# Layer 1's shift in high and low parts on TensorE, the last two transform products between its tiles

### What does this kernel compute?

```python
for l in range(DEPTH):                      # DEPTH = 2, D_MODEL = 1024, SEQ = 1024, CTX_LEN = 256
    mod_x = jax.nn.silu(c) @ ada_w[l] + ada_b[l]          # (1, 3072)
    shift_x, scale_x, gate_x = jnp.split(mod_x[:, None, :], 3, axis=-1)
    hx = _rmsnorm(x, norm_g[l]) * (1 + scale_x) + shift_x
    mod_c = jax.nn.silu(c_ctx) @ ada_w[l] + ada_b[l]      # layer 1 only
    ...
    hc = _rmsnorm(ctx, norm_g[l]) * (1 + scale_c) + shift_c
    if even:                                # the first layer: mLSTM heads and a Fourier mixer
        qkv_x, gates_x, extra_x = _project_even(hx, win_even[e], ...)
        qkv_c, gates_c, extra_c = _project_even(hc, win_even[e], ...)
        ...
        y_b = _fourier_mix(u_b, fw) * jax.nn.silu(z_b)    # fft2 over tokens and channels, real part
```

### What was edited?

The shift part's eight tiles are split into a high part (ScalarE) and a low part (VectorE, written over the tile), silu(c) likewise into `c_high` and `c_both`, and the shift rows become four rows of which two pairs are added. The first transform products of latent tiles 6 and 7 stand between the shift's blocks, and their results are copied by ScalarE instead of VectorE and spilled by SyncE's queue. The loads of the last six shift tiles are issued ahead of those of the gates and the first K tile.

```diff
@@ rings
-            jobs_s += [("tr", i), ("dft", i)]
-        jobs_s[-1:] = [("tr", NCX + i) for i in range(NCC)] + [("dft", NCX - 1)]
+            jobs_s += [("tr", i)] + ([("dft", i)] if i < NCX - 2 else [])
+        jobs_s += [("tr", NCX + i) for i in range(NCC)] + [("dft", NCX - 2), ("dft", NCX - 1)]
@@ SyncE
             for n in range(KB, NB_ADA):
                 load_ada(n)
+            for n in range(NB_ADA, 2 * KB):
+                load_ada(n)
             for i in range(2):
                 sp.wait_ge(st1_spilled[i], 32)
             load(("gates",))
             for i in range(2, 4):
                 sp.wait_ge(st1_spilled[i], 32)
             load(("k", 2 * a))
-            for n in range(NB_ADA, 2 * KB):
-                load_ada(n)
-            spill(sp, NCX - 1)
+            for i in range(NCX - 2, NCX):
+                spill(sp, i)
@@ TensorE
+            def ada_split(n, rows):
+                k = n - KB
+                pe.wait_ge(ada_low, 2 + k)
+                for half in range(2):
+                    c = slice(half * 512, half * 512 + 512)
+                    pe.matmul(rows[0:4, half, :], c_both[:, :, k], ada_hi[k % NB_HI][:, c], start=(k == 0), stop=False)
+                    ins = pe.matmul(rows[0:4, half, :], c_high[:, :, k], ada_lo[n % NB_ADA][:, c], start=False,
+                                    stop=(k == KB - 1))
+                ins.then_inc(RA.done if k == KB - 1 else ada_used, 1)
...
-                if i < NCX - 1:
+                if i < NCX - 2:
                     first_product(i)
...
             for n in range(KB, 2 * KB):
-                if n == KB + 2:
+                if n == KB + 5:
                     pe.wait_ge(row_read, 1)
                     turn_rows(ps[3][:, 0, :], 2).then_inc(row_done, 1)
-                ada_block(n, pair_s)
-            first_product(NCX - 1)
+                ada_split(n, pair_s)
+                if n == KB:
+                    first_product(NCX - 2)
+                if n == KB + 2:
+                    first_product(NCX - 1)
...
-            turn_rows(pair[:, 0, :], 2).then_inc(RA.done, 1)
+            turn_rows(pair[:, 0, :], 4).then_inc(RA.done, 1)
@@ ScalarE
-                if i:
+                if 0 < i < NCX - 1:
                     spill(act, i - 1)
...
+            for dst in (c_high, c_both):
+                ins = act.activation(dst[:, 0:2, :], c_silu[:], ACT.Copy)
+            ins.then_inc(ada_high, 1)
             turned(NCX)
...
+            def ada_high_of(n):
+                k = n - KB
+                act.wait_ge(ada_landed[n % NB_ADA], 16 * (n // NB_ADA + 1))
+                if k >= NB_HI:
+                    act.wait_ge(ada_used, n - NB_HI + 1)
+                elif 2 <= k < 4:
+                    act.wait_ge(ada_used, HIGH_FROM + k - 1)
+                act.activation(ada_hi[k % NB_HI][:], ada_buf[n % NB_ADA][:], ACT.Copy).then_inc(ada_high, 1)
+
+            for n in range(KB, KB + 2):
+                ada_high_of(n)
             act.wait_ge(ada_used, KB)
             act.activation(mod_row[0:2], flat(ps[3][0:2]), ACT.Copy).then_inc(row_read, 1)
+            for n in range(KB + 2, 2 * KB):
+                ada_high_of(n)
+            for i in range(NCX - 2, NCX):
+                pair = RT.wait(act, ("dft", i))
+                act.activation(st1[i][:], flat(pair[0:DFT_M]), ACT.Copy).then_inc(RT.out(("dft", i)), 1)
             highs_to(TI[("k", 2 * FIRST)])
             act.wait_ge(c_tab2, 16)
             act.activation(tab2[1][:], tab2[0][:], ACT.Copy).then_inc(tab_hi, 1)
             pair = RA.wait(act, ("shift",))
             act.wait_ge(row_done, 1)
-            act.activation(mod_row[0:2], flat(pair[0:2]), ACT.Copy).then_inc(RA.out(("shift",)), 1)
+            act.activation(mod_row[:], flat(pair[0:4]), ACT.Copy).then_inc(RA.out(("shift",)), 1)
@@ VectorE
-                if i < NCX - 1:
+                if i < NCX - 2:
                     first_step(i)
...
+            def ada_low_of(n):
+                dve.wait_ge(ada_high, 2 + n - KB)
+                dve.tensor_tensor(ada_lo[n % NB_ADA][:], ada_buf[n % NB_ADA][:], ada_hi[(n - KB) % NB_HI][:].bitcast(F32),
+                                  ALU.subtract).then_inc(ada_low, 1)
+
+            dve.wait_ge(ada_high, 1)
+            dve.memset(c_high[:, 2:4, :].bitcast(F32), 0.0)
+            dve.tensor_tensor(c_both[:, 2:4, :], c_silu[:], c_both[:, 0:2, :].bitcast(F32), ALU.subtract)
+            dve.drain().then_inc(ada_low, 1)
+            for n in range(KB, 2 * KB):
+                ada_low_of(n)
             dve.wait_ge(row_done, 1)
...
-            first_step(NCX - 1)
             pair = RA.wait(dve, ("mods",))
-            modulation(SHIFT0, pair[:, 0, 0:2 * KB], 0)
-            modulation(SHIFT0C, pair[:, 0, 0:2 * KB], 0, 1)
+            modulation(SHIFT0, pair[:, 0, 0:4 * KB], 0, 0, 4)
+            modulation(SHIFT0C, pair[:, 0, 0:4 * KB], 0, 1, 4)
```

More of the change, by code:

```diff
@@ L200, in program @@
         c_silu = const("c_silu", [P, 2, KB])
+        c_both = const("c_both", [P, 4, KB], F32R)
+        c_high = const("c_high", [P, 4, KB], F32R)
         ssq = const("ssq", [P, 14])
@@ L260, in program @@
         NB_ADA = 10
+        HIGH_FROM = 6
         r = Region(HR, HR + size([P, KB, TA]))
@@ L264, in program @@
         ada_buf = [at(f"ada_buf{i}", [P, D], F32, to) for i, to in enumerate(ada_at)]
+        ada_lo = [at(f"ada_lo{i}", [P, D], F32R, to) for i, to in enumerate(ada_at)]
+        ada_hi = [r(f"ada_hi{i}", [P, D], F32R) for i in range(2)]
+        ada_hi += [at(f"ada_hi{2 + i}", [P, D], F32R, ada_at[HIGH_FROM + i]) for i in range(2)]
+        ada_hi.append(at("ada_hi4", [P, D], F32R, HR - size([P, D])))
+        NB_HI = len(ada_hi)
         sq_junk = at("sq_junk", [P, D], F32, HR - size([P, D]))
@@ L535, in program @@
         num_read, hh_gated, hh_sq, y_done = [sem(n) for n in ("num_read", "hh_gated", "hh_sq", "y_done")]
+        ada_high, ada_low = sem("ada_high"), sem("ada_low")
         y_high, y_low, yf_low = sem("y_high"), sem("y_low"), sem("yf_low")
@@ L892, in ada_block @@
                 pe.wait_ge(ada_landed[n % NB_ADA], 16 * (n // NB_ADA + 1))
-                k = n % KB
                 for half in range(2):
-                    ins = pe.matmul(rows[0:2, half, :], c_silu[:, :, k], ada_buf[n % NB_ADA][:, half * 512:half * 512 + 512],
-                                    start=(k == 0), stop=(k == KB - 1))
-                ins.then_inc(RA.done if n == 2 * KB - 1 else ada_used, 1)
+                    ins = pe.matmul(rows[0:2, half, :], c_silu[:, :, n], ada_buf[n % NB_ADA][:, half * 512:half * 512 + 512],
+                                    start=(n == 0), stop=(n == KB - 1))
+                ins.then_inc(ada_used, 1)
+            def ada_split(n, rows):
[7 more added lines that the diff above has]
+                ins.then_inc(RA.done if k == KB - 1 else ada_used, 1)
             def turn_rows(dst, n):
@@ L1760, in _, with modulation @@
                 RT.out(("tr", NCH - 1)), 1)
-            def modulation(row, dst, src, s=0):
-                sums = dst.rearrange("p (k s) -> p k s", s=2)
-                return dve.tensor_tensor(mod[:, row, :], sums[:, :, s], vec[:, ADA_B + 8 * src:ADA_B + 8 * src + 8], ALU.add)
+            def modulation(row, dst, src, s=0, n=2):
+                sums = dst.rearrange("p (k s) -> p k s", s=n)
+                ins = dve.tensor_tensor(mod[:, row, :], sums[:, :, s], vec[:, ADA_B + 8 * src:ADA_B + 8 * src + 8], ALU.add)
+                if n == 4:
+                    dve.drain()
+                    ins = dve.tensor_tensor(mod[:, row, :], mod[:, row, :], sums[:, :, s + 2], ALU.add)
+                return ins
             def gains(n, row, l):
```

### Where does the old version spend its time?

One profiled execution on the slowest core, in us unless ns is written; L12 is line 12 of the kernel. 1 busy time (PEld: TensorE's weight loads), 2 busy tenths in 40 slices (PEclk: granted clock), 3 DMA queues, 4 the chain that ended last, 5 costly groups with the idle time before them and its releaser, 6 DMA issues.

```text
span 901.8 us, 13450 instructions; the slowest of 8 cores (889.8 to 901.8 us)
## 1 busy us (share of the span) xinstructions
PE 843.7 (94%) x4970; PEld 721.2 (80%) x4970; DVE 423.7 (47%) x539; ACT 320.1 (35%) x485; POOL 291.8 (32%) x182
## 2 busy tenths in 40 slices
PE   4998999999897999798999999999998999899996
PEld 3426899899897998698997796787785899799872
DVE  4729758821330114732151266367459455596002
ACT  6826231253031222433437164273375132220001
POOL 1522111304323440324555527429329345200000
PEclk9998999999897999999999999999999999989998
DMA  8965154216713122542466235035142446999930
GB/s 271 322 209 124 47 146 183 55 66 165 166 37 107 42 73 91 167 166 70 119 192 224 94 94 187 24 113 168 48 129 101 163 143 201 320 343 308 293 140 23
DMA packets 44936, 133.82 MB, mean 148 GB/s; under 512 B 11992, under 2 KB 15832, under 8 KB 43592
## 3 DMA queue, kind: packets, MB, share of 16 engines
q1 hardware_dynamic: 35656, 126.93, 44.3%
q10 hardware_dynamic: 9216, 6.03, 2.5%
HBM read 119.25 MB, written 13.70 MB: 147 GB/s over the span
## 4 chain that ended last, share of the span: by engine, by line
PE 65%; DVE 9%; DMA 7%; POOL 6%; issue 3%; ACT 3%; DVEq 3%; POOLq 2%; ACTq 1%; SPq 0%
PE ps L870 14%; PE ps L871 13%; PE ps L872 13%; PE ps L1265 7%; POOL w_lo L497 4%; PE ps L1174 4%; PE ps L895 3%; PE ps L1295 3%; PE ps L1181 2%; DMA hw_scratch<-wt_lo 2%; DMA w_raw<-in_tiles 2%; POOLq L858 2%; PE ps L1278 2%; DMA ada<-in_ada_w 1%; DVE k_t L1880 1%
## 5 line engine op out<-in xcount | busy, mean ns | idle before, releaser
L497 POOL TENSOR_TENSOR w_lo<-w_raw,w_hi 128x1024 fp32r<-128x1024 f32 x70 | 176.2, 2522 | 293.4 <-ACT w_hi L1320 289.7
L870 PE MATMUL ps<-w_hi,h_hi 128*128 128x256 f32 x320 | 94.0, 294 | 2.6 <-DVE w_t L1935 2.6
L871 PE MATMUL ps<-w_lo,h_hi 128*128 128x256 f32 x320 | 93.5, 292 | 0.0
L872 PE MATMUL ps<-w_hi,h_lo 128*128 128x256 f32 x320 | 93.5, 292 | 0.0
L870 PE MATMUL ps<-hw,w_hi 128*128 128x368 f32 (+1 forms) x256 | 87.8, 343 | 0.0
L1320 ACT ACTIVATE w_hi<-w_raw 128x1024 fp32r<-128x1024 f32 x70 | 73.1, 1053 | 40.3 <-DMA w_raw<-in_tiles 38.2
L871 PE MATMUL ps<-hw,w_hi 128*128 128x368 f32 (+1 forms) x256 | 86.4, 337 | 0.0
L872 PE MATMUL ps<-hw,w_lo 128*128 128x368 f32 (+1 forms) x256 | 86.2, 337 | 0.0
L870 PE MATMUL ps<-h_hi,w_hi 128*128 128x512 f32 (+1 forms) x216 | 77.7, 360 | 4.5 <-DVE h_lo L1797 4.5
L1174 PE MATMUL ps<-p_buf,v_tok 128*128 128x368 f32 (+7 forms) x320 | 74.4, 377 | 5.8 <-DVEq L2132 5.4
L1174 PEld LDWEIGHTS ps<-p_buf,v_tok 128*128 128x128 f32 x320 | 53.5, 190 | 30.1 <-issue 12.1
(11 more groups left out here) (291 smaller groups left out, 1676.2 us busy)
## 6 DMA issues: line engine op xcount, KB each, us to landing
w_raw<-in_tiles SPq DMA_DIRECT2D x74, 512.0 KB, 4.2
w_two<-in_tiles SPq DMA_DIRECT2D x28, 1024.0 KB, 6.4
ada<-in_ada_w SPq DMA_DIRECT2D x32, 512.0 KB, 4.8
ada_buf<-in_ada_w SPq DMA_DIRECT2D x16, 512.0 KB, 16.2
x_raw<-in_x_tok SPq DMA_DIRECT2D x8, 512.0 KB, 15.8
hw<-hw_scratch SPq DMA_DIRECT2D x2, 1600.0 KB, 9.4
st_scratch<-st ACTq DMA_DIRECT2D x14, 192.0 KB, 7.5
kt_scratch<-k_t SPq DMA_DIRECT2D x2, 1280.0 KB, 9.9
```

Of the source, the lines that this page charges most:

```text
L497: return eng.tensor_tensor(w_lo[s][:], w_raw[s][:], w_hi[s][:].bitcast(F32), ALU.subtract).then_inc(w_low, 1)
L870: pe.matmul(dst, ah, bh, start=start, stop=False)
L871: pe.matmul(dst, ah, bl, start=False, stop=False)
L872: return pe.matmul(dst, al, bh, start=False, stop=stop)
```

### What were the times without the change?

| | us |
|---|---|
| time, median of 3 runs | 907.46 (904.9 to 936.7) |
| profiled execution, its own time | 903.77 |
| its span on the slowest core (core 7) | 901.8 |
| spans of the eight cores | 889.8 to 901.8 |
| granted TensorE clock, mean of the eight cores | 0.968 to 0.976 |

### What did the forecast say?

The prediction took TensorE to bound the stretch before the K projection, and the other engines' new work to pace it afterwards. Projection 4.4 us earlier, 0.5 us lost to the clock: about 4 us off 907.5, so 903.5 us, range 899 to 909.

### What happened to the run time?

The edit saved 0.5% of the run time.

| | before | changed |
|---|---|---|
| time, median of 22 runs each, us | 908.29 | 903.03 |
| ratio of the times, 95% interval | | 0.995 (0.9931 to 0.9969) |
| ScalarE starts the copy of the shift rows, mean of 8 cores, us | 66.72 | 63.31 |
| K projection starts, mean of 8 cores, us | 73.20 | 69.72 |
| VectorE's first addition to the gate rows, mean of 8 cores, us | 103.60 | 100.19 |

A forecast was written before the change was run, and what follows sets the result against it.

The forecast's parts named there:

- A block falls to 0.95 us: Shift blocks on TensorE: four single-pass matmuls of 512 columns at 0.23 us each, so 0.95 us a block instead of 1.73.
- The stage starts 1.6 us earlier, since one product leaves the loop: Start of the shift stage: one of two moved transform products leaves the transposing loop, so the stage starts about 1.6 us earlier.
- The two products fill waits between blocks, their 3.2 us do not return: Shift blocks on TensorE: both moved transform products fit into waits between blocks, so their 3.2 us add nothing back.
- ScalarE reaches the copy of the shift rows (the row copy) at about 61.7 us: End of the shift stage: ScalarE, after some 10.5 us of work in order, starts the row copy at about 61.7 us, not 66.2.
- The tail from the row copy to the projection stays at 6.5 us: From row copy to K projection: stays about 6.5 us, as VectorE's transform copy goes and two more small additions come.
- 0.5 us lost to the clock: Around TensorE's wait before the K projection: TensorE is less busy beforehand, so the granted clock takes 0.5 us of the gain.
- The rival: sparser blocks lower the clock and the late low weight parts hold the projection: Blocks take 1.9 us each, GpSimd's low weight parts delay the K projection 2 to 4 us, about 911 us; no separate chance.
- 4 us in all, 903.5 us: Whole kernel: likeliest 4 us less than 907.5 us, so 903.5 us; chance 0.95 of staying within 2%.

### Why was the prediction right, and where its steps missed?

The gain was read at two marks, as means over the eight cores of one execution: the start of the first K projection (73.20 us before, 69.72 after) and the gate mark, VectorE's first addition to the gate rows, which ends that projection (103.60 and 100.19 us).

The main cause of the measured 4.5 us, of which the marks follow 3.4 us: each of the shift's eight row blocks takes 0.93 us on TensorE instead of 1.73 us, which removes 6.4 us from the chain that held up the first K projection, and 3.5 us of that arrive at its start. With the plain float32 product put back, and the rest of the change kept, the projection started at 74.05 us and the ratio to the time before was 1.001 (0.9976 to 1.0044). The trace has 1.81 us for two float32 matmuls of 512 columns that stand alone (1.73 us where blocks follow each other), 0.9 us each, against 0.23 us for one of the single-pass kind: about four to one. The Trainium skill, "FP8 and Floating Point Precision", section "TensorE Precision Notes", gives four passes for true FP32; the trace agrees.

Point by point:

- **A block falls to 0.95 us.** Measured 0.93 us.
- **The stage starts 1.6 us earlier, since one product leaves the loop.** The copy of the scale rows starts at 50.45 us instead of 52.19, 1.7 us earlier. With the two products put back it starts at 51.79 us, so the product is 1.3 us of that.
- **The two products fill waits between blocks, their 3.2 us do not return.** This step missed: with both put back, the projection started only 0.6 us later, so moving them brought 0.6 us and not 3.2. There were hardly any waits to fill. From 51.8 to 62.9 us TensorE was busy almost throughout on core 7, since eight blocks (7.4 us), two products (2.8 us) and the turning of the scale rows (0.6 us) make 10.8 us, more than eight low parts at 1.22 us. The prediction's own terms (eight times 0.95 and 3.2 us) add up to the same 10.8 us, but it never set them against the 9.6 us of low parts. So the last block ended at 62.7 us (mean), not at 61.
- **ScalarE reaches the copy of the shift rows (the row copy) at about 61.7 us.** This step failed by 1.6 us: 63.3 us measured. Its 10.5 us of work in order had no waits in it, but the tiles still had to land. On core 7 the DMA engines were busy at 0.96 from 50 to 56 us, ScalarE waited 1.7 us for the last three tiles, and its last high part began at 58.4 us, where the prediction's sum has it near 56.5. Had the loads kept their old order, this term would have been larger still: with the order put back the last high part began at 60.9 us, the row copy at 65.7 us, and the gate mark kept only 1.3 of the 3.4 us. The prediction gave the order of the loads no value of its own.
- **The tail from the row copy to the projection stays at 6.5 us.** 63.31 to 69.72 us, 6.4 us.
- **0.5 us lost to the clock.** At most a small part of it was seen. The granted clock fell to 0.50 around TensorE's wait in both kernels, and the projection stage lasts 30.4 us before (73.20 to 103.60) and 30.5 us after, with an error of 0.3 us. The clock did fall sooner in the changed kernel. On cores 0 and 6 it was at 0.50 when TensorE turned the shift rows into columns, and the turning took 0.98 us there against 0.62 to 0.64 us on the other six; before, it took 0.65 us on every core. On the mean that is below 0.1 us. Core 0 of the changed kernel:

```profile
65.07 0.98 PE L922 MATMUL ps<-ident,mod_row 4*128 4x4 f32 x8 [2.39 <-ACT mod_row L1430]
```

- **The rival: sparser blocks lower the clock and the late low weight parts hold the projection.** Neither came. On core 7 the clock was granted at 1.00 from 50 to 63 us, while the blocks ran, and the earlier fall on cores 0 and 6 came behind the blocks. GpSimd's two low parts of weights ended at 67.0 us on core 7, 2.7 us ahead of the projection.
- **4 us in all, 903.5 us.** The two misses in the sum pulled opposite ways: 3.5 us instead of 4.4 at the start of the projection, and next to no clock loss instead of 0.5, so 3.4 us at the gate mark. The measured 4.5 us (2.8 to 6.3) contain that. That the forecast of 3.9 us (4.4 less 0.5) came so near is in part luck, as the waits that ScalarE's sum left out and the clock loss that did not come offset each other. Whether the 1.1 us between the gate mark and the time is more than noise stays open, and the traces do not show how much of the 3.4 us reaches the end: the first projection that uses `hw` (the modulated input of the core's window) starts at 419.5 us before and 419.6 us after on the mean of eight cores, with errors of 1.6 and 2.1 us.

What ends the stage now was shown by halving TensorE's shift work: its last block ended 1.1 us earlier and the row copy moved by 0.2 us. The landing of the last shift tile and ScalarE's queue behind it (high part, two transform copies, two weight tiles, the small table: 4.9 us from 58.4 to 63.3 us) end it. TensorE is done only 0.6 us before the row copy starts, so shortening ScalarE's queue alone could bring little more. It was not tried alone. With the two products put back ScalarE had 1.9 us less to do, but it began its last high part 1.3 us later and waited 0.4 us for weight tiles on the slowest core, and the row copy came at 63.5 us, 0.15 us behind TensorE's last block.

### What carries over to other kernels?

When a product is moved from plain float32 to high and low parts, price the makers of the parts and the landing of their inputs beside the matmuls: here 6.4 us left TensorE and 3.5 us arrived, as ScalarE waited for tiles and then had 4.9 us of queued work. Such a split needs its tiles earlier than the slow version did, so look at whose loads stand ahead of them; the old order gave back 2.1 of 3.4 us. Where two engines and the loads come out within a microsecond of each other, moving work between them changes little (two products of 1.4 us each, moved in among the blocks, brought 0.4 to 0.6 us), and a further cut on one of them alone gains little (3.7 us of matmuls taken off TensorE brought the row copy 0.2 us).

### What did the runs show of the hardware?

A VectorE instruction took longer where it overlapped with one on GpSimd. GpSimd's low parts of the weights (`w_lo`) moved later with the change, and the first `h_t` of the changed kernel took 1.60 us instead of 0.81 us on core 4, where it ran into them. Core 4 before, VectorE, and core 4 changed, VectorE and then GpSimd:

```profile
70.11 0.81 DVE L1788 TENSOR_SCALAR h_t<-hx,gain,mod 128x1024 f32<-128x1024 f32 x1
```

```profile
65.96 1.60 DVE L1846 TENSOR_SCALAR h_t<-hx,gain,mod 128x1024 f32<-128x1024 f32 x1
...
62.35 4.65 POOL L505 TENSOR_TENSOR w_lo<-w_raw,w_hi 128x1024 fp32r<-128x1024 f32 x2 [16.47 <-ACT w_hi L1343]
```

It went back to 0.81 us on every core with the two products put back, where `w_lo` ran 1.25 us earlier on core 4. With half of the shift's products left out the overlap was about 0.7 us, and `h_t` took 1.23 us on every core. In the changed kernel the longer `h_t` costs only 0.1 us at the projection's start (3.6 instead of 3.5 us from the first `h_hi`), since VectorE waited 0.7 us for ScalarE there before. The Trainium skill, "SBUF — State Buffer", section "SBUF: two separate sides", says that a VectorE operation in a two-port mode and GpSimd lock a shared pair of ports against each other. The trace fits that in direction and roughly in size: 0.8 us longer for 1.0 us of overlap, and 0.4 us longer for 0.7 us, each about 0.25 us less than waiting out the whole overlap would add. The ends of GpSimd's instructions are rough in a trace, and no run here separates this from another cause.

Cores of one execution differ by more than the change is worth. Before it, the first projection that uses `hw` started between 414.1 and 417.2 us on cores 1, 3, 4 and 6, and between 422.3 and 425.2 us on the others. TensorE waited 4.1 us for GpSimd's `v_lo` on core 1 and 7.6 us on core 5:

```profile
PE ps L870 <- POOL v_lo L816: 4.1, 1, 4.1
```

```profile
PE ps L870 <- POOL v_lo L816: 7.6, 1, 7.6
PE ps L870 <- DVE w_t L1935: 1.4, 1, 1.4
```

In the changed kernel other cores were early (1, 2 and 5). What sorts them was not looked into. The time is that of the slowest core, so a gain of 3 us has to be read from marks on all cores or from many runs.
